# Recurrence of a hybrid decoder: the output-gate product on VectorE instead of GpSimd

**Profile.** The page is one execution under the profiler, slowest core; times in us unless marked ns, Lnnn a source line. Parts: engine busy times, 40 slices in busy tenths (PEclk is TensorE's granted clock), DMA queues, the critical chain, the costliest instruction groups (busy, mean ns, idle before and its releaser), DMA issues.

```text
span 2864.5 us, 41163 instructions; the slowest of 8 cores (2861.1 to 2864.5 us)
## 1 busy us (share of the span) xinstructions
PE 2611.6 (91%) x14608; PEld 1241.8 (43%) x14608; DVE 1375.4 (48%) x2413; ACT 840.0 (29%) x1422; POOL 341.2 (12%) x458
## 2 busy tenths in 40 slices
PE   2999999899866999999999999998977779999997
PEld 1444444345423444444444444443443334444443
DVE  1444242666577544533353243246666764453426
ACT  2401101345466421111231111133546654011013
POOL 0000000034354000000000000001334420000000
PEclk8999999999878999999999999999988889999998
DMA  9143040200400522422212122120031041331203
GB/s 176 51 60 45 8 67 12 38 1 2 80 1 17 108 45 60 81 53 37 45 23 45 21 46 45 23 45 5 1 53 28 1 89 32 73 83 44 45 1 123
DMA packets 36598, 129.76 MB, mean 45 GB/s; under 512 B 8496, under 2 KB 8880, under 8 KB 28720
## 3 DMA queue, kind: packets, MB, share of 16 engines
q0 software_dynamic: 16640, 90.86, 19.6%
q1 hardware_dynamic: 19760, 36.27, 4.1%
HBM read 199.99 MB, written 17.98 MB: 76 GB/s over the span
## 4 chain that ended last, share of the span: by engine, by line
PE 78%; DVE 8%; issue 5%; ACT 4%; DMA 2%; POOL 2%; DVEq 0%; ACTq 0%; SPq 0%; POOLq 0%
PE ps L485 22%; PE ps L490 22%; PE ps L511 22%; PE ps L563 4%; DMA x<-xT 2%; PE ps L589 2%; PE ps L425 2%; DVE l_xc L1487 2%; PE ps L752 2%; DVE l_gi L1513 1%; DVE xn L1165 1%; POOL xn L1711 1%; PE ps L529 1%; PE ps L712 1%; POOL l_hgl L1731 1%
## 5 line engine op out<-in xcount | busy, mean ns | idle before, releaser
L485 PE MATMUL ps<-xn,r 128*128 128x512 bf16 (+1 forms) x3520 | 706.9, 344 | 9.4 <-DVE xn L1165 7.1
L1188 DVE TENSOR_TENSOR f_h<-f_sg,ps 128x512 bf16<-128x512 f32 (+1 forms) x440 | 262.1, 597 | 924.4 <-PE ps L490 845.3
L490 PE MATMUL ps<-xn,r 128*128 128x512 bf16 (+1 forms) x3520 | 705.1, 344 | 0.0
L851 ACT ACTIVATE f_sg<-ps 128x512 f32<-128x512 f32 (+1 forms) x440 | 230.6, 525 | 1436.4 <-PE ps L485 1317.6
L511 PE MATMUL ps<-f_h,f_r 128*128 128x512 bf16 (+1 forms) x3520 | 639.1, 344 | 3.7 <-DVE f_h L1188 1.9
L1204 DVE SCALAR_TENSOR_TENSOR x<-ps,x 128x512 f32<-128x512 f32 (+1 forms) x640 | 376.0, 599 | 243.5 <-PE ps L511 236.4
L485 PEld LDWEIGHTS ps<-xn,r 128*128 128x128 bf16 x3520 | 303.9, 98 | 342.9 <-issue 20.0
L490 PEld LDWEIGHTS ps<-xn,r 128*128 128x128 bf16 x3520 | 306.5, 98 | 332.2
L511 PEld LDWEIGHTS ps<-f_h,f_r 128*128 128x128 bf16 x3520 | 302.2, 98 | 337.2 <-issue 4.9
L1165 DVE SCALAR_TENSOR_TENSOR xn<-x,vec,rs 128x512 bf16<-128x512 f32 (+1 forms) x240 | 147.1, 653 | 39.7 <-ACT rs L827 39.7
L563 PE MATMUL ps<-xn,r 128*128 128x512 bf16 (+1 forms) x640 | 128.5, 354 | 32.2 <-DVE h_vw L1325 15.5
(11 more groups left out here) (181 smaller groups left out, 1938.2 us busy)
## 6 DMA issues: line engine op xcount, KB each, us to landing
r<-wgu POOLq DMA_DIRECT2D x44, 1024.0 KB, 15.8
f_r<-wdn POOLq DMA_DIRECT2D x44, 512.0 KB, 10.0
x<-xT SPq DMA_DIRECT2D x4, 2048.0 KB, 17.7
r<-win POOLq DMA_DIRECT2D x8, 1024.0 KB, 16.1
s_F<-sCT SPq DMA_DIRECT2D x16, 512.0 KB, 4.9
oCT<-s_F SPq DMA_DIRECT2D x16, 512.0 KB, 3.4
yT<-x SPq DMA_DIRECT2D x4, 2048.0 KB, 8.8
r<-sCT POOLq DMA_DIRECT2D x4, 1024.0 KB, 15.7
```

The source lines that it names most:

```text
L485: i = pe.e.matmul(pg[:, 0:n], lhsT=wt[:, kc, jj * 128:(jj + 1) * 128], rhs=xn[:, kc, c0:c0 + n], start=(kc == 0), stop=(kc == NKC - 1))
L490: i = pe.e.matmul(pu[:, 0:n], lhsT=wt[:, kc, 256 + jj * 128:256 + (jj + 1) * 128], rhs=xn[:, kc, c0:c0 + n], start=(kc == 0), stop=(kc == ...
L851: act.e.activation(out=sg[u % 2][:, 0:n], in_=ps[(b0 + 2 * u) % 7][:, 0:n], func=AF.Silu).then_inc(act.done, act.tick("sg", l, f, g, u))
L1188: dve.e.tensor_tensor(out=hg[:, jl, c0:c0 + n], in0=sg[u % 2][:, 0:n], in1=ps[(b0 + 2 * u + 1) % 7][:, 0:n], op=ALU.mult).then_inc(dve.don ...
```

**Timings so far.**

| quantity | value |
|---|---|
| time, median of three runs | 2866.05 us |
| profiled execution, its own time | 2865.61 us |
| span of the profiled execution, slowest core | 2864.5 us |
| TensorE matmul busy | 2611.6 us (91%) |
| VectorE busy | 1375.4 us (48%) |
| ScalarE busy | 840.0 us (29%) |
| GpSimd busy | 341.2 us (12%) |
| output-gate product on GpSimd (L1731), 32 of 128x512 | 32.1 + 9.2 us |
| GpSimd's other product (L1719), 32 of 128x512 | 46.6 us, mean 1455 ns |
| VectorE convolution steps (L1487), 120 in number | 108.7 us, mean 906 ns over all its forms |

**Computes.**

```python
xp = jnp.concatenate([conv_buf, xr], axis=1)
xc = W['conv_b'][l] + sum(xp[:, j:j + T] * cw[j] for j in range(CONV_WIDTH))
r = jax.nn.sigmoid(xb @ w_rg_a + b_rg_a)      # per block of 64 channels
i = jax.nn.sigmoid(xb @ w_rg_x + b_rg_x)
log_a = -LRU_C * r * jax.nn.softplus(-W['lru_lambda'][l])
a = jnp.exp(log_a)
b_in = jnp.sqrt(-jnp.expm1(2.0 * log_a)) * (i * xc)
A, Hc = lax.associative_scan(linear_scan_combine, (a, b_in), axis=1)
h_l = Hc + A * h0[:, None]
h_l = h_l * lax.rsqrt(jnp.mean(h_l * h_l, axis=-1, keepdims=True) + EPS) * W['g_lru_out'][l]
y_l = h_l * jax.nn.gelu(yg)
mix = jnp.concatenate([h_m, y_l], axis=-1) @ W['w_out'][l]
```

**Patch.** The function for GpSimd's output-gate product goes, and VectorE gets one with the same operands and the same waits. VectorE makes the products of channel groups 0 and 1 behind the scans of groups 1 and 2, that is, ahead of the next tile's second and third convolutions, and those of groups 2 and 3 behind the next tile's last convolution. The waits on the product follow it from GpSimd to VectorE. The last tile (80 tokens) had its product on VectorE already.

```diff
@@ act_lru_gelu, act_lru_gates
         if t > 0:
-            act.wait_ge(pool.done, pool.at("hgl", l, t - 1, cc))
+            act.wait_ge(dve.done, dve.at("hgl", l, t - 1, cc))
@@
+    def dve_gate_out_long(l, t, cc):
+
+        n = TILES[t][1]
+        dve.wait_ge(act.done, act.at("gelu", l, t, cc))
+        dve.wait_ge(dve.done, dve.at("h", l, t, cc))
+        if t == 0:
+            dve.wait_ge(pe.done, pe.at("num", l, NCH - 1))
+        else:
+            dve.wait_ge(dve.done, dve.at("yl", l, t - 1, cc))
+        dve.e.tensor_tensor(out=hgl_at(l, t)[:, cc, 0:n], in0=gi[:, cc, 0:n], in1=glb[:, cc, 0:n], op=ALU.mult).then_inc(
+            dve.done, dve.tick("hgl", l, t, cc))
@@ dve_yl
-            dve.wait_ge(pool.done, pool.at("hgl", l, t, cc))
+            dve.wait_ge(dve.done, dve.at("hgl", l, t, cc))
@@ dve_lru
             if t > 0:
                 dve_scan(l, t - 1, 1)
+                dve_gate_out_long(l, t - 1, 0)
             dve_conv(l, t, 1)
             if t > 0:
                 dve_scan(l, t - 1, 2)
+                dve_gate_out_long(l, t - 1, 1)
             dve_conv(l, t, 2)
             if t > 0:
                 dve_scan(l, t - 1, 3)
                 dve_carry(l, t - 1)
             dve_conv(l, t, 3)
+            if t > 0:
+                dve_gate_out_long(l, t - 1, 2)
+                dve_gate_out_long(l, t - 1, 3)
@@ pool_lru
             if t > 0:
-                pool_gate_out(l, t - 1, 0)
                 pool_gated(l, t - 1, 2)
             pool_halo(l, t, 2)
             if t > 0:
-                pool_gate_out(l, t - 1, 1)
                 pool_gated(l, t - 1, 3)
             pool_halo(l, t, 3)
             pool_gate_in(l, t, 0)
             pool_gate_in(l, t, 1)
-            if t > 0:
-                pool_gate_out(l, t - 1, 2)
             pool_gate_in(l, t, 2)
             pool_gate_in(l, t, 3)
-            if t > 0:
-                pool_gate_out(l, t - 1, 3)
```

More of the change, by code:

```diff
@@ L1720, in pool_gated @@
             pool.done, pool.tick("gm", l, t, cc))
[L1722 to L1732, removed]
     def pool_lru(l):
```

**Forecast.** A loop through all four engines, once per token tile, was taken to set the pace, no engine being full. 1.1 us per tile over 8 tiles gives 9 us, all on the path: 2857 us, range 2850 to 2864.

**After the run.** Faster: a run takes 0.53% less time than it did.

The changed kernel takes 2852.12 us against 2866.05 us, both medians of five runs; the ratio of the undisturbed runs is 0.9947, 95% interval 0.9933 to 0.9961, which is about 15 us less (11 to 19).

A forecast was written before the change was run, and what follows sets the result against it.

The forecast's parts named there:

- two products ahead of the last convolution pay for themselves, allow 0.3 us of shift: VectorE, each tile: two products add 1.38 us, each removed GpSimd product gives back about 0.84 us; 0.3 us shift allowed.
- the last convolution falls to 2.46 us and the two products behind it end 1.4 us earlier: VectorE, tile's end: three convolution steps from 3.61 to near 2.46 us; the products behind end near 848.0 instead of 849.41.
- a loss of 0.5 us: Last convolution on VectorE: if a GpSimd cast still disturbs one step, 0.5 us of the gain is lost.
- all of it lies on the path, four tiles in each of two layers: Recurrences: 1.1 us per tile, 8 x 1.1 = 9 us, all on the path because TensorE waits for the last gate.
- without a gap: Recurrence of each layer: VectorE is busy without a gap while it makes a tile's convolutions and scans.
- the collisions stay and the kernel takes about 2871 us: VectorE gets four times 0.69 us, GpSimd's collisions stay, last product about 0.6 us later; no own chance, slower 0.09.

**Why the prediction was right, and where its sizes were off.**

The kernel was forecast at 2857 us, 9 us faster, and took 2852.12, with a ratio of 0.9947 (0.9933 to 0.9961), about 15 us faster. The mechanism was right; the gain per tile was sized too small, 1.1 us where the trace shows 1.6. Of the 15 us, 12.6 lie in the two recurrences; the rest was not traced.

**The main cause.** GpSimd's products held up VectorE's instructions, and the move takes four of these collisions per tile away. With VectorE making the products and GpSimd still making idle ones at the old places, for which nobody waited, the kernel took 2871.3 us: 5 us more than before the change and 20 us more than with it. With three one-operand casts at each place instead, which kept GpSimd busy for longer in all (1.35 us unhindered against 1.04), it took 2860.97. So GpSimd's busy time and its place in the queue do not explain the gain; what its products do to VectorE does. Without that relief the move would have been a loss. Every convolution step of 128x512 that took longer than the undisturbed 0.75 us, 222 in six traces of one core, ends 0.54 to 0.55 us behind the end of a GpSimd instruction, be it a product or a cast. The step waits for that instruction to end, and a long one costs it more: a product of 1.16 us stretched a step to 1.60 us, a cast of 0.45 us to 0.88. Whether the second operand matters beside the length, no run here separates.

**The step "two products ahead of the last convolution pay for themselves, allow 0.3 us of shift".** Right in kind, mis-sized: the stretch of scans and convolutions became 0.50 us shorter per tile, from 18.58 to 18.08, instead of 0.3 longer. The forecast's own terms already gave a gain, 1.38 us of work against 2 x 0.84 = 1.68 of relief; the 0.3 us allowed the other way is the term that was most off. The product was priced at 0.69 us, the duration of a neighbouring instruction; by starts of successive instructions it costs 0.58, and two of them lengthened the stretch by 1.06 us when the collisions stayed. The relief was taken as 0.84 us per product from one convolution step (1.60 instead of 0.76 us; the trace has 0.75 for an undisturbed step) and measured 0.78, as 1.56 us for two. Over eight turns this 0.8 us is worth some 6 us, more than the 3.6 us by which the recurrences' gain exceeded the forecast; the next step took part of it back.

**The step "the last convolution falls to 2.46 us and the two products behind it end 1.4 us earlier".** Mis-sized the other way: the three steps fell from 3.61 to 2.94 us, not 2.46, because GpSimd's casts still stand beside them. The forecast had named this as a loss of 0.5 us, and that is what it is. From the end of the last scan to ScalarE's last gate the time fell by 1.09 us per tile, 7.70 to 6.61, where the forecast's 1.1 us per tile and 0.3 us of shift together ask for 1.4. Here both sides of the change are needed. In the tile shown VectorE was through with its last convolution at 847.27 before the change, but the gate had to wait for GpSimd's last product, which ended at 849.41. With the products moved and the collisions kept, by idle products in the old places, the stretch became 0.23 us shorter; with the collisions gone too, another 0.86.

**The step "all of it lies on the path, four tiles in each of two layers".** Right: from the last gate to the next tile's first scan the time is unchanged, 12.46 and 12.47 us, so nothing was given back later. The two recurrences together fell from 382.3 to 369.7 us. Moving only the two products behind the last convolution gave about 9 us (ratio 0.9969) and only the two ahead about 4 us (0.9985); each keeps its own stretch's gain, and in the recurrences they make 10.3 of the 12.6 us together. One premise was not quite so: VectorE is not without a gap, it waits 1.04 us for ScalarE ahead of the last convolution, before the change and after it alike.

**The rival, "the collisions stay and the kernel takes about 2871 us".** It did not come about, but its price was good: putting idle products back on GpSimd made just that case, and it took 2871.3 us, with 0.83 us more per tile in the stretches where the forecast had 0.6.

The Trainium skill, "SBUF — State Buffer", section "SBUF: two separate sides", says that VectorE and GpSimd share a pair of ports as an exclusive lock for a whole instruction, which a VectorE instruction with two inputs in SBUF takes against a GpSimd one that reads SBUF. The trace agrees in that the lengthened steps all end 0.54 to 0.55 us behind the GpSimd instruction. It agrees for casts too: beside casts recorded with 0.94 us each a step grows only from 0.75 to 0.91 us, but it ends just as far behind them, and unhindered such a cast takes 0.60.

The Trainium skill, "GPSIMD Engine Reference", section "4.1 Engine selection", advises VectorE for elementwise products and calls GpSimd about twice as slow with two inputs. The trace agrees, 1.15 us against 0.58 by starts.

**What to carry to other kernels.**

An elementwise product that is handed to GpSimd to relieve VectorE may cost VectorE more than making it would: here 0.78 us of delay against 0.53 us of work, ahead of the last convolution. Where work stays on GpSimd, short instructions cost VectorE less than a long one: three idle casts of 0.45 us at each place lengthened the recurrences by 7.1 us, one idle product of 1.04 us by 17.4, though they differ in their operands too. Before pricing such a move, look in the timeline for VectorE instructions of one kind with two durations, and for what GpSimd does beside the long ones. To split the price from the relief, make the move and leave an idle instruction of the same kind at the old place.

**What the runs showed that was not expected.**

GpSimd suffers in the same way. Its copies of 3 elements per partition take 0.18 us when nothing hinders them and 1.11 beside a scan of VectorE, and they end as the scans end: at 821.04 beside a scan that ends at 821.06, and at 827.34 beside one that ends at 827.37. The timeline in the kernel after, GpSimd and then VectorE's two scans:

```profile
819.62 0.18 POOL L1717 COPY l_xet<-l_car 128x3 f32<-128x3 f32 x1
819.93 1.11 POOL L1720 COPY l_car<-l_xet 128x3 f32<-128x3 f32 x1
...
826.23 1.11 POOL L1717 COPY l_xet<-l_car 128x3 f32<-128x3 f32 x1
```

```profile
819.78 1.28 DVE L1513 TENSOR_TENSOR_SCAN l_gi<-l_gr,l_hcar,l_gi 128x512 f32<-128x512 f32 x1 [1.47 <-POOL l_gi L1736]
...
825.08 2.29 DVE L1513 TENSOR_TENSOR_SCAN l_gi<-l_gr,l_hcar,l_gi 128x512 f32<-128x512 f32 x1
```

And a VectorE instruction with one tensor operand is held up as well: the first step of a convolution, with scalars from the vector table, took 1.40 us beside an idle product and 0.54 without one.
